# Trunk step on one core: unsplit row gathers, gate transposes, an early input load and a first projection in two halves

**Profile.** One profiled execution on the slowest core, in us unless ns is written; L12 is line 12 of the kernel. 1 busy time (PEld: TensorE's weight loads), 2 busy tenths in 40 slices (PEclk: granted clock), 3 DMA queues, 4 the chain that ended last, 5 costly groups with the idle time before them and its releaser, 6 DMA issues. The chain is left out here.

```text
span 1574.2 us, 18279 instructions
## 1 busy us (share of the span) xinstructions
PE 1450.7 (92%) x6721; PEld 763.9 (49%) x6721; DVE 761.2 (48%) x1846; ACT 308.7 (20%) x680; POOL 85.0 (5%) x97
## 2 busy tenths in 40 slices
PE   5999898999888999899999999999998998989975
PEld 2335445444355443456666666454443446454432
DVE  0244303644565643576666666026545455156434
ACT  1104302111124111231111111022111125031101
POOL 0000001000110000100000000010001010100001
PEclk9999999999998999999999999999999999999997
DMA  9999977799895998935555554546998730059995
GB/s 362 331 338 325 387 285 287 290 422 422 331 364 208 396 424 365 318 120 180 179 175 173 173 173 160 197 199 249 421 423 345 294 114 0 1 228 399 423 422 198
DMA packets 152278, 436.87 MB, mean 278 GB/s; under 512 B 6944, under 2 KB 63104, under 8 KB 123136
## 3 DMA queue, kind: packets, MB, share of 16 engines
q1 hardware_dynamic: 136816, 396.93, 66.1%
q10 hardware_dynamic: 11920, 26.24, 4.4%
q0 software_dynamic: 3456, 12.58, 2.3%
HBM read 414.20 MB, written 21.53 MB: 277 GB/s over the span
## 5 line engine op out<-in xcount | busy, mean ns | idle before, releaser
L975 PE MATMUL bank<-gate_up_weights,hT_gathered 128*64 128x512 f32 (+1 forms) x1280 | 256.4, 602 | 16.1 <-SPq L535 15.2
L975 PEld LDWEIGHTS bank<-gate_up_weights,hT_gathered 128*64 128x64 f32 (+1 forms) x1280 | 83.1, 133 | 181.8 <-issue 181.6
L813 PE MATMUL bank<-panel,hT 128*128 128x512 f32 x384 | 166.4, 592 | 1.7 <-ACT hT L1903 1.7
L989 PE MATMUL bank<-down_weights,actT 128*64 128x512 f32 (+1 forms) x640 | 138.5, 603 | 2.2 <-ACT actT L2105 2.2
L643 PE MATMUL bank<-panel,hT 128*128 128x512 f32 x288 | 129.8, 609 | 4.7 <-ACT hT L1903 2.4
L1397 DVE SCALAR_TENSOR_TENSOR ada_sums<-panel,cond_columns,ada_sums 128x384 f32<-128x384 f32 x224 | 121.2, 611 | 0.0
L813 PEld LDWEIGHTS bank<-panel,hT 128*128 128x128 f32 x384 | 72.8, 190 | 89.9 <-issue 89.4
L960 PE MATMUL bank<-h_hi,P 128*128 128x512 f32 x216 | 95.9, 444 | 3.1 <-DVE h_lo L1586 3.1
L643 PEld LDWEIGHTS bank<-panel,hT 128*128 128x128 f32 x288 | 55.0, 194 | 77.7 <-issue 77.7
L960 PE MATMUL bank<-h_lo,P 128*128 128x512 f32 x216 | 88.9, 412 | 0.0
L643 PE MATMUL bank<-panel,oT 128*128 128x512 f32 x192 | 84.3, 595 | 1.3 <-ACT oT L2014 1.3
(11 more groups left out here) (327 smaller groups left out, 1909.9 us busy)
## 6 DMA issues: line engine op xcount, KB each, us to landing
gate_up_weights<-in_gate_up_halves SPq DMA_DIRECT2D x148, 1024.0 KB, 13.7
down_weights<-in_down_rows SPq DMA_DIRECT2D x74, 1024.0 KB, 13.7
panel<-in_w_ada SPq DMA_DIRECT2D x27, 2048.0 KB
panel<-in_w_ada SPq DMA_DIRECT2D x16, 1536.0 KB
ada_panel_third<-in_w_ada SPq DMA_DIRECT2D x9, 2048.0 KB
y_by_slot<-y_rows ACTq DMA_DIRECT2D x32, 512.0 KB, 8.2
panel<-in_ret_w_in SPq DMA_DIRECT2D x16, 1024.0 KB
panel<-in_attn_w_qkv SPq DMA_DIRECT2D x6, 2048.0 KB
```

Of the source, the lines that this page charges most:

```text
L813: last = PE.matmul(ps[t][:], hT[:, k, t * 128:(t + 1) * 128], panel[f % 2][:, k, :], start=k == 0, stop=k == KD - 1)
L975: last = PE.matmul(ps[2][width * s:width * s + width, :], hg[:, j, k, width * s:width * s + width], gu_ring[w][:, 2 * k // KD, :, k % (KD ...
L989: last = PE.matmul(ps[6 + half][width * s:width * s + width, :], actT[:, c, width * s:width * s + width], dn_ring[w][:, c, half * 512:half ...
```

**Timings so far.**

- time, median of 3 runs: 1576.84 us (1572.36 to 1578.01)
- profiled execution: its time / its span: 1576.01 us / 1574.2 us
- PE busy: 1450.7 us (92%)
- DVE busy: 761.2 us (48%)
- ACT busy: 308.7 us (20%)
- granted TensorE clock, mean: 0.97
- granted clock, 270 to 300 us / 320 to 400 us: 0.83 / 1.00
- DMA share, 60 to 80 us / 80 to 120 us / 160 to 200 us: 0.79 / 0.91 / 1.05
- DMA share, 360 to 400 us (expert rows of layer 0): 1.01

**Computes.**

```python
for i in range(DEPTH):                       # 4
    mp = _adaln(c_ctx, w_ada[i], b_ada[i])   # silu(cond) @ w + b, six parts: shift, scale, gate, twice
    ms = _adaln(c, w_ada[i], b_ada[i])
    hp = _modulate(_rmsnorm(xp, norm1[i]), mp[0], mp[1])
    hs = _modulate(_rmsnorm(xs, norm1[i]), ms[0], ms[1])
    # kind 0: p = h @ w_qkv; q, k normalised per head; rotary; softmax attention; @ w_o
    # kind 1: pooling mixer; kind 2: retention
    xp = xp + mp[2] * yp
    xs = xs + ms[2] * ys
    hp = _modulate(_rmsnorm(xp, norm2[i]), mp[3], mp[4])
    hs = _modulate(_rmsnorm(xs, norm2[i]), ms[3], ms[4])
    xp = xp + mp[5] * _moe(hp, *moe_args)    # top-1 group of 4, top-2 experts in it, of 16 experts
    xs = xs + ms[5] * _moe(hs, *moe_args)

# _moe: act = silu(t @ w_gate[e]) * (t @ w_up[e]) * gates;  y = sum_e act @ w_down[e];  256 wide
```

**Modification.** The token rows are kept unsplit as float32 (`htok`), so a half gather is three float32 matmuls, and VectorE no longer works out the low parts. Gates are spread by transposes. The input x is loaded ahead of the modulation panels, panels 1 and 2 change places, and the first projection of layer 0 is done over the first four blocks of its sum as soon as two of the modulation panels are through, and over the other four later, with other PSUM banks. One modulation panel moves from the pooling layer to the end of layer 0's attention. The diff, cut to its core:

```diff
@@ -152,7 +152,7 @@
     latent = keep("latent_of_slot", [ROWS + 1])
     ones = keep("ones", [128])
     moe_gate = keep("moe_gate", [2, D])
-    Pm = keep("P", [2, TILES, SLOTS], R)
+    Pm = keep("P", [2, TILES, SLOTS])
     small_at = top[0]
     keep("small_place", [3 * FE])
     lpart = keep("logit_parts", [T])
...
@@ -205,7 +205,7 @@
                                                 ("unit_rank", [TILES, UNITS]), ("unit_share", [TILES, UNITS]),
                                                 ("weighted_table", [TILES, SLOTS]), start=base + size([TILES, D]))
     assert y_end <= mix0
-    (hlo, hhi), _ = region(("h_lo", [TILES, D], R), ("h_hi", [TILES, D], R), start=mix0)
+    (_, htok), _ = region(("unused3", [TILES, D]), ("h_tokens", [TILES, D]), start=mix0)
     (silu, act, actT), small_end = region(("silu", [FE]), ("act", [FE]), ("actT", [2, SLOTS]), start=small_at)
     assert small_end <= small_at + size([3 * FE])
     (gdiff, grow), _ = region(("gate_difference", [D]), ("gate_of_slot", [D]), start=gate_at)
...
@@ -247,8 +247,8 @@
     in_retention = lambda l: l == 2
     FIRST_ADA = 4
     STATIC_ADA = 3 * WIDE_P
-    WOVEN = STATIC_ADA - 5
-    STACKS = ((0, FIRST_ADA), (FIRST_ADA, WIDE_P), (WIDE_P, 2 * WIDE_P), (2 * WIDE_P, WOVEN), (WOVEN, STATIC_ADA))
+    WOVEN = STATIC_ADA - 4
+    STACKS = ((0, 2), (2, FIRST_ADA), (FIRST_ADA, WIDE_P), (WIDE_P, 2 * WIDE_P), (2 * WIDE_P, WOVEN), (WOVEN, STATIC_ADA))
     woven = ((15, 16), (17, 18), (19,), (20, 21), (22,), (23,), (24,), (25,))
     first_panel = {}
     prj_base = {}
...
@@ -426,16 +426,16 @@
         sp.dma_start(vecs[0:96, 1:3, :], A["b_ada"].rearrange("l (c n) -> (l c) n", n=128)
                      .rearrange("(a r) n -> r a n", a=2)).then_inc(sem("vec_landed"), 16)
         sp.dma_start(kb[:], A["k_base"]).then_inc(sem("const_landed"), 16)
+        sp.dma_start(x[:, 0, :], A["x_prompt"][0]).then_inc(sem("x_landed"), 16)
+        sp.dma_start(x[:, 1:3, :], A["x_sample"][0].rearrange("(a p) n -> p a n", p=128)).then_inc(sem("x_landed"), 16)
         load_ada(0)
         load_ada(1)
-        sp.dma_start(x[:, 0, :], A["x_prompt"][0]).then_inc(sem("x_landed"), 16)
-        sp.dma_start(x[:, 1:3, :], A["x_sample"][0].rearrange("(a p) n -> p a n", p=128)).then_inc(sem("x_landed"), 16)
+        f = first_panel["mix", 0]
+        load_next(f)
         load_ada(2)
         load_ada(3)
-        f = first_panel["mix", 0]
-        load_next(f)
+        load_ada(4)
         load_next(f + 1)
-        load_ada(4)
         load_ada(5)
         for st in range(9):
             if st % 3 == 2:
...
@@ -559,6 +559,8 @@
         atleast(sp, "state_stored", 16 * RH)
 
 
+    QKV_BANKS = ((0, 2, 4), (5, 6, 3), (0, 1, 2))
+
     def pe_turn(pe, n, t):
 
         pe.wait_ge(sem("diag"), TILES * n + t + 1)
...
@@ -576,9 +578,8 @@
     def pe_broadcast(bank, v, c, half):
 
         for q in range(4):
-            last = PE.matmul(ps[bank][:, q * 128:(q + 1) * 128],
-                             mods[:, v * KD + 4 * half + q, c:c + 1].broadcast_to([128, 128]), ident,
-                             start=True, stop=True)
+            last = PE.transpose(ps[bank][:, q * 128:(q + 1) * 128],
+                                mods[:, v * KD + 4 * half + q, c:c + 1].broadcast_to([128, 128]), ident)
         return last
 
     def pe_gate_bc(pe, n, v, banks):
...
@@ -659,27 +660,46 @@
                 last.then_inc(sem("qkT_ps"), 1)
 
 
-        for i in range(3):
+        def project_k(t, lo, hi):
+            for k in range(lo, hi):
+                last = PE.matmul(ps[QKV_BANKS[0][t]][:], hT[:, k, t * 128:(t + 1) * 128], panel[f % 2][:, k, :],
+                                 start=k == 0, stop=k == KD - 1)
+            return last
+
+        if l == 0:
+            panel_landed(pe, f)
+            for t in range(TILES):
+                pe.wait_ge(sem("hT_dve"), t + 1)
+                project_k(t, 0, KD // 2)
+                if t:
+                    pe_static_product(pe, t + 1)
+            pe_static_columns(pe, 1)
+            for t in range(TILES):
+                pe.wait_ge(sem("hT_act"), t + 1)
+                project_k(t, KD // 2, KD).then_inc(sem("proj_done"), 1)
+                pe_static_product(pe, FIRST_ADA + t)
+
+        for i in range(0 if l else 1, 3):
             panel_landed(pe, f + i)
             if i == 2:
                 pe.wait_ge(sem("qkv_sb"), 9 * a + 3)
             for t in range(TILES):
                 if i == 0:
-                    if l and t == 1:
+                    if t == 1:
                         pe_turn(pe, 2 * l, 1)
                         pe_turn(pe, 2 * l, 2)
                     pe_hT(pe, 2 * l, t)
-                pe_project(pe, f + i, t, KD, lambda k, t: hT[:, k, t * 128:(t + 1) * 128], (0, 4, 0)[i] + t)
+                pe_project(pe, f + i, t, KD, lambda k, t: hT[:, k, t * 128:(t + 1) * 128], QKV_BANKS[i][t])
                 if l == 0 and 3 * i + t < WIDE_P - FIRST_ADA:
                     pe_static_product(pe, FIRST_ADA + 3 * i + t)
         pe.wait_ge(sem("qkv_sb"), 9 * a + 6)
         if l == 0:
-            pe_static_columns(pe, 1)
+            pe_static_columns(pe, 2)
         pe.wait_ge(sem("cache_landed"), 32 * (a + 1))
         pe.wait_ge(sem("qk_ready"), 3 * TILES * a + 2 * TILES)
         turn(range(0, HEADS), (4, 5, 6))
         if l == 0:
-            pe.wait_ge(sem("mods_ready"), 2)
+            pe.wait_ge(sem("mods_ready"), 3)
             pe.wait_ge(sem("qkv_sb"), 9 * a + 9)
             pe_gate_bc(pe, 0, 2, (0, 1, 2, 3))
             for i in range(4):
...
@@ -757,10 +777,10 @@
                 if (i, t) == (4, 2):
                     pe_turn(pe, 2 * l + 1, 0)
                 pe_project(pe, f + i, t, HEADS, lambda k, t: oT[:, k, t * 128:(t + 1) * 128], (0 if i == 3 else 3) + t)
-                if l == 0 and 3 * (i - 3) + t < 5:
+                if l == 0:
                     pe_static_product(pe, 26 + 3 * (i - 3) + t)
         if l == 0:
-            pe_static_columns(pe, 3)
+            pe_static_columns(pe, 4)
 
     def pe_pool(pe, l):
         f = first_panel["mix", l]
...
@@ -768,7 +788,7 @@
         pe_turn(pe, 2 * l, 2)
         for t in range(TILES):
             pe_hT(pe, 2 * l, t)
-        pe.wait_ge(sem("mods_ready"), l + 2)
+        pe.wait_ge(sem("mods_ready"), l + 3)
         for idx in range(WOVEN, STATIC_ADA):
             pe_static_product(pe, idx)
             if idx == WOVEN + 1:
...
@@ -956,9 +976,8 @@
     def pe_gather(pe, j, half, signal):
 
         for t in range(TILES):
-            for n, part in enumerate((hhi, hlo)):
-                last = PE.matmul(ps[half][:], Pm[:, j, t, :], part[:, t, half * 512:half * 512 + 512],
-                                 start=t == 0 and n == 0, stop=t == TILES - 1 and n == 1)
+            last = PE.matmul(ps[half][:], Pm[:, j, t, :], htok[:, t, half * 512:half * 512 + 512],
+                             start=t == 0, stop=t == TILES - 1)
         last.then_inc(sem(signal), 1)
 
     def pe_gathered_T(half):
...
@@ -1109,12 +1128,10 @@
             last = PE.transpose(ps[0][:, a * 96:(a + 1) * 96], vecs[0:96, a, :], ident[0:96, 0:96])
         last.then_inc(sem("vT_ps"), 1)
         pe.wait_ge(sem("cond_ready"), 1)
+        for t in range(TILES):
+            pe_turn(pe, 0, t)
         pe_static_product(pe, 0)
         pe_static_product(pe, 1)
-        for t in range(TILES):
-            pe_turn(pe, 0, t)
-        pe_static_product(pe, 2)
-        pe_static_product(pe, 3)
         pe_static_columns(pe, 0)
         passes = []
         for l in range(depth):
...
@@ -1122,9 +1139,9 @@
                 pe_turn(pe, 2 * l, 0)
             (pe_attention, pe_pool, pe_retention)[l % 3](pe, l)
             pe_route(pe, l)
-            pe.wait_ge(sem("h_lo"), 2 * TILES * l + TILES)
+            pe.wait_ge(sem("h_tokens_sb"), 2 * TILES * l + 2 * TILES - 1)
             pe_row_gather(pe, l, 0, 0)
-            pe.wait_ge(sem("h_lo"), 2 * TILES * (l + 1))
+            pe.wait_ge(sem("h_tokens_sb"), 2 * TILES * (l + 1))
             pe_row_gather(pe, l, 0, 1)
             pe_row_T(pe, l, 0)
             for q in range(ROWS):
...
@@ -1821,9 +1830,11 @@
         for l in range(depth):
             if l == 0:
                 collect(0)
-                finish_mods(0, (0, 1))
+                finish_mods(0, (0, 1), 1, 0, KD // 2)
                 for t in range(TILES):
                     evacuate(0, 0, t)
+                collect(1)
+                finish_mods(0, (0, 1), 2, KD // 2, KD)
             if l % 3 == 0:
                 attention(l)
             elif l % 3 == 1:
...
@@ -1831,15 +1842,12 @@
             else:
                 retention(l)
             if l == 1:
-                collect(4)
+                collect(5)
             residual(l)
             if l == 0:
-                collect(3)
+                collect(4)
             route(l)
             place(0, rt[:, 192:240].rearrange("p (t e) -> p t e", t=TILES), 0, 2, "row_P", 1)
```

(5 more changed lines are left out.)

**Estimate beforehand.** The prediction took TensorE to bound the kernel in the expert rows, with the DMA engines nearly full. Its terms, 69 + 8 - 9 - 6 - 2 - 2 = +58 us, gave 1635 us, with 1619 to 1648 us for eight in ten.

**After the run.** New time over old: 1.0362, so slower.

The changed kernel takes 1632.10 us (median of 4 runs, 1628.62 to 1636.36), the kernel before 1575.78 us in the same comparison. The ratio is 1.0362, with a 95% interval of 1.034 to 1.0385. The profiled execution took 1636.36 us, with a span of 1634.6 us.

A forecast was written before the change was run, and what follows sets the result against it.

The forecast's parts named there:

- The term of the steady rows: Expert rows: unsplit half gather grows from 1.50 to about 2.6 us, adding 2.2 us a row, about 69 us in all.
- The first gather of a layer: Start of each layer's expert rows: 5.3 us at half pace becomes 7 to 8 us unsplit; +8 us over four layers.
- the waits for the low parts: First gather of a layer: these waits, under 1 us, go away with the unsplit gather.
- The wait for late weights: Last layer: TensorE's wait for its late weights shrinks by 2 us.
- only eases: Expert rows: the DMA engines are nearly full, but a longer row only eases them.
- TensorE is what bounds the kernel in the rows: Expert rows: TensorE has no wait in a steady row of 14.82 us, so all added gather time lies on the path.
- The gains elsewhere: Outside the gathers: 9 us from early x and projection, 6 us from gates, 2 us from the moved panel.
- the case that only the gains stay: Gathers: unsplit f32 costs no more than the split pair, 1.5 us a half; time 1560 us; faster given 0.03.
- The input load and the projection in two halves: Kernel start: x lands first and half the projection fills TensorE's waits; 9 us gained.
- The gates by transposes: Gates: 64 recorded instructions of 7.31 us halve in layer 0, gaining 3.7 us, and about 2 us in layer 1.
- The moved panel: Modulation panel moved to the end of layer 0's attention: brings 1 to 2 us.

**Why the prediction was right in its sum, and which of its terms were off.**

**The main cause: the type of the gather's matmuls.** An unsplit gather has half as many matmuls, but on plain f32. In the rows, at a granted clock of 1.00, f32 matmuls of 512 columns are recorded as two instructions 0.43 us apart, 0.86 us each; float32r ones start 0.23 us apart. Three of the first take 2.7 us, six of the second 1.5 us. The row grew from 14.82 to 17.20 us with TensorE never idle, in four layers of eight periods. With the unsplit gather alone, all else as before, the kernel took 1638.83 us against 1575.74 us; with the split put back into the changed kernel, 1570.64 us. So the gather costs 61 to 63 us, and everything else in the change gains 5 to 7 us: 5.1 us beside split gathers, 6.7 us beside unsplit ones. The Trainium skill, page "FP8 and Floating Point Precision", section "TensorE Precision Notes", gives true FP32 as four passes through the array. The measured 0.86 us against 0.23 us for float32r, 3.7 to 1, is near that.

**The term of the steady rows was right in kind and a little small.** I forecast that a half gather grows from 1.5 to about 2.6 us, which is 2.2 us a row and 69 us in all. Measured: 18.5 us for a layer's eight periods, 2.3 us each, so 74 us over four layers before the shorter wait of the last row is taken off. A half takes 2.68 us.

**The first gather of a layer was oversized: forecast +8 us, measured +4.5 us.** I read a half pace from layer 0 and took it for all four layers, with 7 to 8 us for the unsplit gather. In the changed kernel the gathers took 7.11, 6.85, 7.31 and 6.67 us, near that. But the waits for the low parts that went away were 3.1 us in all (0.56, 0.97, 0.97 and 0.56 us) and not under 1 us, and in layers 1 to 3 the kernel before had run only the first seven or eight of its twelve matmuls at half pace. From the ranks' product to the first gate-and-up product, the four layers add up to 47.3 us against 42.7 us. With the unsplit gather alone it was 43.1 us, so this term moves with the clock of the moment. There, in layer 0, TensorE had waited 0.68 and 0.27 us and the gather took 5.40 us, all at full pace; over 270 to 290 us the granted clock averaged 0.91 against 0.74 before. In layers 2 and 3, behind a wait of 2.1 us for the routing, it took 6.98 and 7.54 us. In the changed kernel all four gathers stood behind such a wait, of 2.1 to 2.2 us. These are single executions, and what sets the clock there wasn't isolated.

**The wait for late weights was mis-sized: forecast -2 us, measured -12.9 us, with 4.4 us given back behind it.** One layer needs extra weights for its ninth row, and TensorE waited 15.22 us for them. I thought only of the time added between their release and their use. But at 14.82 us a row the loads ran at 423 GB/s, and the queue was behind: the last gate-and-up loads were issued from 1513.3 us on and their row started at 1539.7, 26 us later. At 17.20 us a row they ran at 393 GB/s, and the same span was 16 us (1579.8 to 1595.75). That a longer row "only eases" the loads was right in direction, and worth 13 us there. The stretch behind it, the last row and the end, then took 38.85 us and not 34.46 us: the long wait had hidden the fetch of the rows' results, and now it begins 8.9 us behind the row's start instead of 6.0 us ahead of it, TensorE waits 2.12 us in its last sums, and the granted clock at the end is lower (0.67 against 0.79 over the last 20 us). I had no such term.

**TensorE bounds the row, but not the kernel alone.** I forecast that TensorE is what bounds the kernel in the rows, and that the nearly full DMA engines only gain room. It does bound the steady row: with only the high parts gathered, three float32r matmuls for a half, it fell from 14.82 to 13.70 us. But the kernel took 1574.58 us in one run against 1575.74 us. In the last layer the wait for the extra weights grew from 15.22 to 25.29 us, so the loads took back all that its rows had gained. In the other layers new waits of 1.6 to 2.2 us, in part for weights, came up in each ninth row, and the stretches between the layers' rows grew by 12.1 us at a slightly lower clock; how these share the rest isn't shown. Lengthening the row costs nearly all that is added, shortening it gave almost nothing. The Trainium skill, page "DMA: Bandwidth & Descriptors", section "Where 436 GB/s comes from", puts the ceiling of the ports at 435 GB/s; the 423 GB/s of the trace lie just under it.

**The gains elsewhere were too large: forecast 17 us, measured 5 to 7.** The 2 us of the late weights are left out of the forecast. With the gathers split as before, all the other parts gave a ratio of 0.9976 (0.9961 to 0.9991), 5.1 us between the medians. So 1560 us, my figure for the case that only the gains stay (1577 less the 19 us of the sum would be 1558), was too low as well: it came to 1570.64 us.

- The input load and the projection in two halves: forecast 9 us, measured 2.2 us at the second panel's first product (71.26 to 69.08 us). Where TensorE had waited 8.2 and 2.8 us for modulation panels, it now waits 7.4 us for the scale computed from x and 4.3 us for the projection panel; all waits up to 71 us add to 21.8 us before and 20.9 us after. Work done early isn't time gained while loads feed each step. With the product of modulation panel 0 put ahead of the turns of x, the same point moved by another 0.4 us only.
- The gates by transposes: forecast 3.7 us in layer 0 and 2 us in layer 1. TensorE's work there went from 7.31 to 3.66 us, as forecast, and from 7.68 to 3.92 us, more than forecast. In layer 0 a part came back as waits: right behind the gates the changed kernel leads by 5.46 us (134.65 to 129.19 us), and two products later, behind a new wait of 1.11 us, by 4.29 us.
- The moved panel: forecast a gain of 1 to 2 us. In the changed kernel with the split gathers put back, the stretch from layer 0's ninth to layer 1's first row is 6.0 us shorter, the panel's and the transposes' doing together. But the panel's product now stands at the end of layer 0's attention, and the lead of 3.4 us at the last attention projection (251.47 to 248.10 us) is 3.35 us of delay by the first expert row: the product takes 1.9 us, TensorE waits 1.19 and 2.23 us for scales behind it, and the granted clock averages 0.90 against 1.00 over 250 to 270 us. How much of that is the panel and how much the clock wasn't separated.

The total, +58 us forecast against +56, hides this. In the two profiled executions, 60.4 us apart, the steady rows cost 74.2 us (forecast 69), the first gathers 4.5 us (8), the late weights gave 12.9 us and took 4.4 us back (forecast: gave 2), and all the rest gave 9.8 us (17). That is 10 us too much loss on the gathers and the wait, 5 us too little on the rows and 7 us too much gain elsewhere. The 9.8 us are more than the 5 to 7 us above, as the stretches between the rows move with the gathers too: with the unsplit gather alone, the three from a layer's ninth row to the next layer's first changed by -4.1, +4.3 and -1.7 us. That the errors took each other away was luck. The direction wasn't: it rested on the term of the steady rows, and that one outweighs all others together.

**What to carry to other kernels.**

Count a matmul by its type as well as its number: two float32r products were cheaper than one f32 product of the same shape, 0.46 against 0.86 us, so a 0/1 gather of f32 rows is better split where TensorE sets the time. Before crediting a saving, look at what stands second: where rows keep the loads at 423 GB/s, TensorE's savings can come back as waits for weights (10 us in the last layer here), and its losses are softened by them. And add up the waits of a stage before and after a reordering, not only the one that is removed; a long wait also hides work that comes out once the wait is gone.

**What the runs showed of the hardware that was not expected.**

- An f32 gather behind short waits (0.68 and 0.27 us) ran at full pace, 5.40 us for twelve records, while the twelve float32r matmuls behind waits of 2.17 and 0.56 us started 0.43 us apart and not 0.23, and took 5.3 us: no faster, at an average granted clock of 0.74 against 0.91 over 270 to 290 us. What lowered the clock wasn't isolated.
- Taking half of the gathers' matmuls away lowered the steady row by 1.12 us and left the kernel's time as it was, 1574.58 in one run against 1575.74 us: with the loads at 423 GB/s in both, their backlog showed in the last layer's ninth row (25.29 us of wait against 15.22 us), not in the steady ones.
